# Loading the first norm's input rows in the conditioning stage, ahead of the projection weights

## The reference, cut to the part around the change

Conditioning vectors give a shift and a scale. The input rows (512 of `x`, 256 of `ctx`, 1024 wide) are normed and modulated with them, and then projected by the first mixer, a gated delta scan. What follows (experts, a second layer, a second block) is left out here.

## Time and profile before

| what | value |
| --- | --- |
| median of three runs | 4489.26 us (4480.05 to 4496.9) |
| the profiled execution | 4492.66 us |
| its span in the profile | 4490.5 us |
| mean granted TensorE clock | 0.947 of full speed |
| PE busy | 3929.7 us (88% of the span) |
| DVE / ACT busy | 1968.1 us / 951.6 us |
| an input row tile, from issue to landing | 12.2 to 13.6 us |

### The profile page before, as it was taken

How to read it: one execution, slowest core, us unless ns; L and a number is a source line. 1 busy time by engine, 2 the same in 40 slices (tenths; PEclk the granted TensorE clock), 3 DMA queues, 4 the chain that set the end, 5 groups by cost and what they waited for, 6 DMA issues and landing times. The chain is left out here.

```text
span 4490.5 us, 66355 instructions
## 1 busy us (share of the span) xinstructions
PE 3929.7 (88%) x27976; PEld 2576.2 (57%) x27976; DVE 1968.1 (44%) x3633; ACT 951.6 (21%) x2285; POOL 475.0 (11%) x582
## 2 busy tenths in 40 slices
PE   5989999995999969899799677776998999898998
PEld 2567558772444436565677332222447878457877
DVE  2667557654222213463655411113135445565445
ACT  2434334411000012341531100001122000441000
POOL 0024013200111110340510011110000000000000
PEclk8999999997999989899999799998889999999999
DMA  5410430026999961211212699995202222122221
GB/s 201 169 56 9 141 113 16 18 78 226 385 389 385 392 233 38 71 44 57 86 52 71 235 390 392 392 398 182 79 5 75 94 75 89 56 80 75 85 85 52
DMA packets 249350, 681.61 MB, mean 152 GB/s; under 512 B 17105, under 2 KB 35166, under 8 KB 249054
## 3 DMA queue, kind: packets, MB, share of 16 engines
q1 hardware_dynamic: 234462, 656.39, 39.1%
q0 software_dynamic: 14592, 20.98, 2.3%
HBM read 653.90 MB, written 23.43 MB: 151 GB/s over the span
## 5 line engine op out<-in xcount | busy, mean ns | idle before, releaser
L713 PE MATMUL bank<-hT_b,weight_ring 128*128 128x384 f32 x1792 | 589.7, 489 | 3.1 <-PEq L178 2.5
L713 PEld LDWEIGHTS bank<-hT_b,weight_ring 128*128 128x128 f32 x1792 | 337.8, 190 | 249.2 <-issue 24.3
L2903 PE MATMUL bank<-weight_ring,xs_b 128*32 128x512 f32 x2640 | 314.6, 629 | 60.3 <-DMA weight_ring<-in_moe_w_up 53.9
L2903 PE MATMUL bank<-weight_ring_extra_b,xs_b 128*32 128x512 f32 x2480 | 275.4, 594 | 33.5 <-DMA weight_ring_extra_b<-in_moe_w_up 33.5
L2136 PE MATMUL bank<-mixed_b,swiglu_sums_b 128*128 128x256 f32 x1056 | 235.2, 379 | 4.1 <-DVE swiglu_sums_b L2183 4.1
L2960 ACT ACTIVATE moe_silu_b<-bank 128x256 f32<-128x256 f32 x80 | 25.5, 383 | 1002.3 <-PE bank L2903 1002.3
L2903 PEld LDWEIGHTS bank<-weight_ring,xs_b 128*32 128x32 f32 x2640 | 83.7, 115 | 266.3 <-issue 182.4
L2971 DVE TENSOR_SCALAR xs_b<-bank,factor_b,mod_b 128x64 f32<-128x64 f32 (+1 forms) x384 | 95.5, 325 | 298.5 <-PE bank L2886 298.5
L2136 PEld LDWEIGHTS bank<-mixed_b,swiglu_sums_b 128*128 128x128 f32 x1056 | 200.5, 190 | 32.0 <-issue 4.8
L2872 POOL DMA_INDIRECT residual<-moe_out_b,slot_row_parts x80 | 124.0, 1550 | 722.6 <-DVE moe_out_b L2985 707.9
L2903 PEld LDWEIGHTS bank<-weight_ring_extra_b,xs_b 128*32 128x32 f32 x2480 | 78.6, 110 | 208.5 <-issue 176.5
(11 more groups left out here) (528 smaller groups left out, 6833.0 us busy)
## 6 DMA issues: line engine op xcount, KB each, us to landing
weight_ring_extra_b<-in_moe_w_down SPq DMA_DIRECT2D x34, 2048.0 KB
weight_ring<-in_moe_w_gate SPq DMA_DIRECT2D x66, 1024.0 KB
weight_ring<-in_moe_w_up SPq DMA_DIRECT2D x66, 1024.0 KB
weight_ring_extra_b<-in_moe_w_gate SPq DMA_DIRECT2D x62, 1024.0 KB
weight_ring_extra_b<-in_moe_w_up SPq DMA_DIRECT2D x62, 1024.0 KB
weight_ring<-in_moe_w_down SPq DMA_DIRECT2D x30, 2048.0 KB
weight_ring<-in_ada_w SPq DMA_DIRECT2D x24, 2048.0 KB
weight_ring<-in_ssd_w_in SPq DMA_DIRECT2D x12, 2048.0 KB
```

Of the source, the lines that this page charges most:

```text
L713: last = pe.matmul(acc, w[:, k, c * P:(c + 1) * P], hT[:, k, h * half:(h + 1) * half], start=(k == 0), stop=(k == KT - 1))
L2903: last = pe.matmul(in_bank(g)[lanes[c], :], xs[:, e % 2, kt, g * GROUP:(g + 1) * GROUP], w[:, k, :, c * COLS:(c + 1) * COLS], start=(kt == 0),
```

```diff
--- before.py
+++ after.py
@@ -351,7 +351,7 @@
                                     op0=ALU.add, op1=ALU.mult)
 
 
-def ada(core):
+def ada(core, X):
 
 
     mod = core.mods[0]
@@ -360,6 +360,9 @@
 
         @block.sync
         def _(sp):
+            core.ring.feed(sp, "ada0_0")
+            for t in range(TT):
+                sp.dma_start(X[:, t, :], input_rows(core, t)).then_inc(core.input_loaded[t // 2], 16)
             core.ring.feed(sp, f"ada0_{ADA_FIRST - 1}")
 
         @block.tensor
@@ -558,18 +561,18 @@
             last.then_inc(self.sem["moved_on_vector"], 1)
 
 
-def norm_rows(core, X, groups, sources, hT, factor, shift, xn, last_load, gain_source=None):
+def norm_rows(core, X, groups, sources, hT, factor, shift, xn, last_load, gain_source=None, loaded_before=None):
 
     names = (Renorm.POST if gain_source is not None else ()) + Renorm.PRE
     G = len(groups)
     with ExitStack() as own, core.stage("gain_loaded", *[f"loaded{g}" for g in range(G)], *names) as (
             block, gain_loaded, *sems):
-        loaded, sems = sems[:G], sems[G:]
+        loaded, sems = loaded_before or sems[:G], sems[G:]
         gain = core.sb(own, "gain_row", D) if gain_source is not None else None
         junk = core.sb(own, "squares", D)
 
         def ready(engine, g, q):
-            engine.wait_ge(loaded[g], 16 * len(sources(g)))
+            engine.wait_ge(loaded[g], 16 * len(groups[g]))
 
         steps = Renorm(core, own, sems, groups, X, ready, lambda g, q, i: core.bank[4 * (g % 2) + 2 * q + i], junk[:],
                        xn, hT, factor, shift, X if gain is not None else None,
@@ -577,7 +580,7 @@
 
         @block.sync
         def _(sp):
-            for g in range(G):
+            for g in range(G if sources else 0):
                 for target, source in sources(g):
                     sp.dma_start(target, source).then_inc(loaded[g], 16)
             if gain is not None:
@@ -3338,17 +3341,19 @@
     return slice((t - first) * P, (t - first + 1) * P)
 
 
-def first_norm(core, own, source, last_load):
+def first_norm(core, own, source, last_load, X=None):
 
     hT = core.sb(own, "hT", KT, T)
     groups = [[t, t + 1] for t in range(0, TT, 2)]
     with ExitStack() as inner:
-        X = core.sb(inner, "X", TT, D)
+        before = core.input_loaded if X is not None else None
+        X = core.sb(inner, "X", TT, D) if X is None else X
         xn = core.sb(inner, "xn", TT, D)
         norm_rows(core, lambda t: X[:, t, :], groups,
-                  lambda g: [(X[:, t, :], source(t)) for t in groups[g]], lambda t: hT[:, :, tile_cols(t)],
+                  None if before else lambda g: [(X[:, t, :], source(t)) for t in groups[g]],
+                  lambda t: hT[:, :, tile_cols(t)],
                   lambda t: core.factor[:, 0, :, int(t < TC)], lambda t: core.mod[:, 0:KT, int(t < TC)],
-                  lambda g, q, t: xn[:, t, :], last_load)
+                  lambda g, q, t: xn[:, t, :], last_load, loaded_before=before)
     return hT
 
 
@@ -3361,7 +3366,7 @@
 
     O = kept.rearrange("p (t h c) -> p t h c", t=TT, h=GH)
     with ExitStack() as own:
-        hT = first_norm(core, own, lambda t: input_rows(core, t), f"ada0_{ADA_FIRST - 1}")
+        hT = first_norm(core, own, None, f"ada0_{ADA_FIRST - 1}", kept.rearrange("p (t n) -> p t n", t=TT))
         with ExitStack() as scans:
             dec = Decays(core, scans, "gdn", GH)
             dec.beta = core.sb(scans, "gdn_beta", TT, 2, GH)
@@ -3562,8 +3567,9 @@
             with ExitStack() as conditioning:
                 core.c32 = core.sb(conditioning, "c_padded", KT, GROUP)
                 core.ada_pick = core.sb(conditioning, "ada_pick", 2)
-                ada(core)
                 kept = core.sb(conditioning, "heads_out", TT * D)
+                core.input_loaded = [nc.alloc_semaphore(name=f"input_rows_loaded_{g}") for g in range(TT // 2)]
+                ada(core, kept[:].rearrange("p (t n) -> p t n", t=TT))
                 gdn_layer(core, kept[:])
                 moe_layer(core, 0, list(range(TT)), kept[:].rearrange("p (k n) -> p k n", k=KT))
         core.mod, core.factor = second
```

## The result

| what | before | after |
| --- | --- | --- |
| median, 15 runs each | 4485.59 us (4480.05 to 4500.48) | 4473.19 us (4465.38 to 4481.86) |
| the profiled execution, its span | 4492.66 us, 4490.5 us | 4468.36 us, 4466.2 us |
| mean granted TensorE clock in it | 0.947 | 0.949 |

The ratio is 0.9968 with a 95% interval of 0.9958 to 0.9978, which on 4485.59 us is 14.4 us less (9.9 to 18.8).

A forecast was written before the change was run, and what follows sets the result against it. The prediction took the kernel to be bound by a transfer where the change acts. Its one saving, 13.7 us of waiting for the rows, gave 4489.3 - 13.7 = 4475.6, forecast as 4476 us, range 4465 to 4487.

The forecast's parts named there:

- The main cause: Before the first norm: rows issued ahead of 4 MB of weights (10.6 us) move the first square from 57.63 to about 43.9.
- The step that missed: Start of the norm's stage: still opens near 43.8, hanging on the products, so 13.7 us leave the path.
- The total: Whole kernel: 4489.3 - 13.7 = 4475.6 us, predicted as 4476; chance 0.85 of within 0.5%.
- The norm's length: First norm, between 57.6 and 79.8 us: stays as long, with the same work on PE, DVE and ScalarE.
- No new wait: After the norm's start: displaced weights land by about 57.5, ahead of the projection near 66, so nothing returns as a wait.
- Slower by the clock: Whole run: mean granted clock sinks from 0.947 to 0.937, PE's 3930 us grows by 42, about 4517 us; chance 0.03.

## Why the prediction was right, and the step that missed

- **The main cause.** Before the change the first norm's rows waited behind 4 MB of weights that stood ahead of them in SyncE's queue and were needed only after the norm; no engine computed from 43.0 to 57.6 us. Putting the rows ahead of those weights takes that wait away. This is what the prediction said, and the runs bear it out. With the change the kernel took 4473.19 us against 4485.59 us (ratio 0.9968, 0.9958 to 0.9978), and the norm's first square started at 46.78 us instead of 57.63. With the rows issued in the same stage and into the same buffer as with the change, but behind the weights (from 41.74 us instead of 26.47), it started at 57.43 and the kernel was at 1.0006 of before (0.9987 to 1.0026). With the order alone changed, in the old stage and buffer, the rows were issued at 44.80, even later than the 43.65 before, and yet it started at 51.12 (ratio 0.9978, 0.9960 to 0.9995). This is the behaviour that the Trainium skill describes under "DMA: Bandwidth & Descriptors", section "Queues, rings and completion order": on each DMA engine a queue's descriptors are consumed in ring order. The trace agrees: rows issued at 41.74 behind 4 MB were first used at 57.43.
- **The step that missed.** The prediction let the norm's stage open near 43.8, "since its start hangs on the products". It hangs on every engine of the stage before, SyncE among them, which issues the loads, and the prediction put SyncE's issues at nothing. With rows and weights still queued in front of them, SyncE's last two issues of that stage, 2 MB of weights each, took 2.23 and 3.17 us, against 0.37 and 0.58 us for the same two before the change, and ended at 45.95 instead of 41.73. So the square moved by 10.9 us instead of 13.7: that term of the sum was mis-sized by 2.9 us. With those weights issued in the next stage instead, the square started at 43.65 and the first projection at 65.77 instead of 68.90, close to the 43.9 and 66 that the prediction had counted on.
- **The total.** The forecast was 4476 us, 13.7 us below a median of three runs (4489.3); over 15 runs the kernel before has 4485.59, and the ratio gives 14.4 us less (9.9 to 18.8). That this comes so near 13.7 is partly luck: the total doesn't tell 10.9 from 13.7, only the trace's first 80 us does.
- **The norm's length.** It was to stay as long: from first square to first projection it took 22.15 us before and 22.12 after.
- **No new wait.** The displaced weights were in before 59 us and used from 68.90 on; at the first expert product, 1,000 us later, the lead was still 10.6 us. There it was 0.3 us with the rows behind the weights and 6.2 us with the order alone changed, close to their 0.2 and 6.5 us at the first square. With the last weights left to the next stage it was 4.0 of 14.0 us, in an execution whose granted clock was 0.78 over 47 us on the way, against 0.89 before. The six row tiles right behind the fourth conditioning product's weights did not hold that product back either (38.52 us against 38.75).
- **Slower by the clock.** That the earlier start would fall badly with the clock didn't happen in sum: the mean granted clock was 0.949 in the profiled execution after, 0.947 before.

## What to carry to other kernels

Read from the trace which transfer an idle stretch waits for, and then what stands in front of it in the same queue; if that is used only later, the order of the issues is the cheapest thing to change. Use the time in which the queue runs dry between two stages. Before moving issues into a stage that ends with a barrier of all engines, ask when the issuing engine itself will be done: leave the last issues to the next stage if much is still queued ahead of them. Here that brought the first projection 3.1 us forward in the trace; the total did not resolve it.

## What the runs showed that was not expected

- The same issue took SyncE longer with more queued ahead of it. The fifth conditioning tile's load of 2 MB took SyncE 0.58 us before the change, with one 2 MB load just issued ahead of it; 3.17 us with the change, with that load and part of the rows ahead; 2.42 us when it was left to the norm's stage, still behind them; and 3.18 us with the order alone changed. What limits it was not tried.
- Six loads of 512 KB issued in a row did not land one by one at the queue's rate. With the order alone changed, the first pair (1.05 MB) released the square 6.3 us after the first issue, when 1.2 x 17 + 2 x 299 + 2 x 393 + 1.1 x 417 = 1,863 thousand bytes had been moved: some 0.8 MB of later loads had moved before the first pair was complete, and the first 1.2 us moved almost nothing.
- TensorE's granted clock differed between executions in the same stretch of work: 0.53 in the kernel before and 0.87 in the changed one over 32 us of full PE work in the forgetting attention, 3.2 ms after the change's place. Why was not tried. One profiled span is therefore no measure of a change of 10 us in 4,500.
